# Last three expert pairs worked one after another instead of a tile ahead, and result rows summed on VectorE and by identity products

**Trace summary.** One profiled execution on the slowest core, in us unless ns is written; L12 is line 12 of the kernel. 1 busy time (PEld: TensorE's weight loads), 2 busy tenths in 40 slices (PEclk: granted clock), 3 DMA queues, 4 the chain that ended last, 5 costly groups with the idle time before them and its releaser, 6 DMA issues.

```text
span 664.9 us, 7128 instructions
## 1 busy us (share of the span) xinstructions
PE 591.0 (89%) x2803; PEld 292.3 (44%) x2803; DVE 222.2 (33%) x544; ACT 121.6 (18%) x289; POOL 71.4 (11%) x87
## 2 busy tenths in 40 slices
PE   3999799999999999999999955999978868697992
PEld 2887247445554554444444642333323323232340
DVE  3649798820112221222202361221211111111117
ACT  2320364001632325100001220011100000000010
POOL 9300000300000000000000001111111111110025
PEclk9999799999999999999999975999999989889897
DMA  9928005891101121130694185699999999999957
GB/s 235 242 80 314 13 4 188 97 172 65 63 26 40 63 64 63 64 113 13 239 424 190 64 317 206 276 410 421 419 419 419 418 420 421 420 421 421 386 199 282
DMA packets 47032, 151.46 MB, mean 228 GB/s; under 512 B 6043, under 2 KB 24011, under 8 KB 34704
## 3 DMA queue, kind: packets, MB, share of 16 engines
q1 hardware_dynamic: 39088, 136.32, 53.2%
q0 software_dynamic: 6272, 11.71, 7.6%
q10 hardware_dynamic: 1632, 2.88, 1.4%
HBM read 142.13 MB, written 16.74 MB: 239 GB/s over the span
## 4 chain that ended last, share of the span: by engine, by line
PE 60%; DMA 14%; DVE 12%; SPq 10%; issue 2%; ACT 1%; POOL 0%; POOLq 0%; ACTq 0%; DVEq 0%
PE bank L1474 30%; PE bank L1786 9%; DMA hT<-in_w_expert_up 9%; PE bank L1711 8%; SPq L512 5%; PE bank L1812 4%; DVE slot L1066 3%; SPq L517 3%; SPq L513 2%; DMA xr<-in_x 2%; DVE slot L1073 2%; DMA slot<-expert_rows 1%; PE bank L1769 1%; PE bank L1642 1%; DMA expert_rows<-gates,early 1%
## 5 line engine op out<-in xcount | busy, mean ns | idle before, releaser
L1474 PE MATMUL bank<-hT,ring 128*128 128x512 f32 x256 | 113.1, 597 | 0.0
L1786 PE MATMUL bank<-slot,gates 128*64 128x512 f32 x240 | 79.9, 649 | 19.4 <-DMA ring<-in_w_expert_up 10.4
L1474 PEld LDWEIGHTS bank<-hT,ring 128*128 128x128 f32 x256 | 47.6, 190 | 57.9 <-issue 57.8
L658 POOL DMA_INDIRECT xs<-normed_rows,early x16 | 16.2, 1016 | 404.2 <-DVE early L1374 277.2
L1409 DVE SCALAR_TENSOR_TENSOR gates<-bank,early,gates 128x256 f32<-128x256 f32 x16 | 7.7, 484 | 147.0 <-ACT gates L899 140.8
L1711 PE MATMUL bank<-ring,gates 128*128 128x512 f32 x128 | 55.6, 592 | 0.0
L1786 PEld LDWEIGHTS bank<-slot,gates 128*64 128x64 f32 x240 | 23.2, 149 | 66.6 <-issue 63.7
L1786 PE MATMUL bank<-free,gates 128*64 128x512 f32 x80 | 40.9, 659 | 8.8 <-DMA hT<-in_w_expert_up 8.8
L1474 PE MATMUL bank<-ring,hT 128*128 128x256 f32 x192 | 43.6, 390 | 1.8 <-DMA ring<-in_w_in 1.8
L1474 PE MATMUL bank<-slot,ring 128*128 128x512 f32 x96 | 42.8, 593 | 0.0
L1786 PE MATMUL bank<-hT,gates 128*64 128x512 f32 x80 | 40.9, 659 | 0.0
(11 more groups left out here) (284 smaller groups left out, 676.7 us busy)
## 6 DMA issues: line engine op xcount, KB each, us to landing
slot<-in_w_expert_gate SPq DMA_DIRECT2D x17, 1024.0 KB, 26.9
slot<-in_w_expert_up SPq DMA_DIRECT2D x17, 1024.0 KB, 26.5
slot<-in_w_expert_down SPq DMA_DIRECT2D x17, 1024.0 KB, 29.0
ring<-in_w_in SPq DMA_DIRECT2D x13, 1024.0 KB, 10.1
ring<-in_w_expert_down SPq DMA_DIRECT2D x10, 1024.0 KB, 27.5
free<-in_w_expert_gate SPq DMA_DIRECT2D x5, 1024.0 KB, 25.5
free<-in_w_expert_up SPq DMA_DIRECT2D x5, 1024.0 KB, 29.3
ring<-in_w_expert_gate SPq DMA_DIRECT2D x5, 1024.0 KB, 27.0
```

The costliest lines, as they stand in the source:

```text
L658: pool.indirect_dma_start(xe[:, u % 2, :], None, hrow, bass.IndirectOffsetOnAxis(at, 0), bounds_check=last_token, oob_is_err=False).then_i ...
L1474: ins = pe.matmul(dst, lhsT, rhs, start=(n == 0), stop=(n == len(pairs) - 1))
L1786: ins = pe.matmul(gu[u % 2][r, :], xeT[:, u % 2, k, r], w[h][:, :, k, :], start=(k == 0), stop=(k == KD - 1))
```

**Timings so far.**

| what | value |
|---|---|
| median of 3 runs | 664.72 us |
| the profiled execution: its own time, its span | 666.67 us, 664.9 us |
| PE, DVE, ACT, POOL busy | 591.0, 222.2, 121.6, 71.4 us |
| DMA of the core from 600 to 625 us | 420 to 424 GB/s, share 1.01 to 1.02 |
| DMA of the core from 625 to 635 us, and from 635 to 643 us | 300 GB/s, 112 GB/s |
| `down(12)`: 16 products at L1812 from 605.63 us | 3.65 us |
| granted TensorE clock from 600 to 613 us, and from 613 to 625 us | 0.98, 0.74 |
| last product of `down(14)` begins at | 633 us |
| result loads issued (L583) from | 641.45 us |
| result sums on GpSimd (L686), first begun, last ended | 645.69 us, 659.56 us |
| first store of the output issued (L588) | 649.51 us |

**Computes.**

```python
def hierarchical_moe(x, w_group_router, b_group_router, w_expert_router, b_expert_router,
                     w_gate, w_up, w_down):
    ...
    y = jnp.zeros_like(t)
    for grp in range(N_GROUPS):
        hid = (jax.nn.silu(jnp.einsum('td,edf->tef', t, w_gate[grp]))
               * jnp.einsum('td,edf->tef', t, w_up[grp]))
        y = y + jnp.einsum('tef,efd->td', hid * combine[:, grp, :, None], w_down[grp])
    return y.reshape(bsz, s, d)

def reference(...):
    ...
        x = x + merged @ w_out[layer]
        x = x + hierarchical_moe(rms_norm(x, g_ffn[layer]), ...)
```

**Patch.** From tile 13 on TensorE no longer works a tile ahead: `turn_hidden(12)` and `down(12)` come before `gate_up(13)`, then each tile has its `gate_up`, `turn_tile` of the next, `turn_hidden` and `down`; ScalarE and VectorE follow in the same order. The loads match: the down weights of tile i - 1 are loaded ahead of the gate and up weights of tile i. GpSimd's sums of the result rows are gone. For the first four pieces VectorE adds both result rows one after the other; for the last four it adds the first, and TensorE adds the second to the piece's bank by a product with the identity.

```diff
--- before.py
+++ after.py
@@ -58,6 +58,7 @@
 SLOTS = 4
 ROWS = P // 2
 TILES = NE // 2
+AHEAD = 13
 NR = NGRP + NE
 LIST = 5
 EPS = 1e-6
@@ -405,8 +406,7 @@
         zero_set, rows_zeroed = sem("zero_set"), sem("rows_zeroed")
         last_gate_done = sem("last_gate_done")
         last_gate_in = [sem(f"last_gate{h}_loaded") for h in range(2)]
-        hot_done, half_done, spread_done, y_sum = sem("last_hot_done"), sem("down_half_done"), sem("last_rows_spread"), \
-            sem("result_rows_summed")
+        hot_done, half_done, spread_done = sem("last_hot_done"), sem("down_half_done"), sem("last_rows_spread")
         moe_done, y_in, out_ready, stored = sem("moe_done"), [sem(f"results{n}_in") for n in range(2 * TT)], \
             sem("out_ready"), sem("stored")
 
@@ -561,15 +561,23 @@
             gate_and_up(5, 5, 0)
             down_weights(5, 5, 0)
 
-            for i in range(3, TILES - 1):
+            def tile_gate_and_up(i):
                 for h, s in enumerate(slots_of(*tiles[i])[0]):
                     gate_and_up(s, 2 * i + h, i - 2)
+
+            def tile_down(i):
+                for h, s in enumerate(slots_of(*tiles[i])[0]):
+                    down_weights(s, 2 * i + h, i - 2)
+
+            for i in range(3, AHEAD):
+                tile_gate_and_up(i)
                 if i > 3:
-                    for h, s in enumerate(slots_of(*tiles[i - 1])[0]):
-                        down_weights(s, 2 * i - 2 + h, i - 3)
+                    tile_down(i - 1)
+            for i in range(AHEAD, TILES - 1):
+                tile_down(i - 1)
+                tile_gate_and_up(i)
+            tile_down(TILES - 2)
             last = slots_of(*tiles[-1])[0]
-            for h, s in enumerate(slots_of(*tiles[-2])[0]):
-                down_weights(s, 2 * TILES - 4 + h, TILES - 4)
             for h, s in enumerate(last):
                 sp.wait_ge(gu_done, TILES - 3)
                 sp.dma_start(gu_w[s][:, 0:BLOCK], eg[NE - 2 + h]).then_inc(last_gate_in[h], 16)
@@ -681,10 +689,6 @@
                 if i + 4 < TILES:
                     gather(*tiles[i + 4])
                 scatter(*tiles[i])
-            for n in range(len(pieces)):
-                pool.wait_ge(y_in[n], 16)
-                pool.tensor_tensor(y[n][:, 0, :], y[n][:, 0, :], y[n][:, 1, :], ALU.add).then_inc(y_sum, 1)
-
             def more(n, u, j):
                 gather(n, u)
                 scatter(n, u)
@@ -911,13 +915,18 @@
                 scattered(act, n, u)
                 act.activation(oe[:, u % 2, 512:D], ob[1][:, :], ACT.Copy).then_inc(oe_act, 1)
 
-            for i in range(TILES):
+            for i in range(AHEAD):
                 if i:
                     hidT_out(*tiles[i - 1])
-                if i < TILES - 1:
-                    silu(*tiles[i])
+                silu(*tiles[i])
                 if i:
                     half_out(*tiles[i - 1])
+            hidT_out(*tiles[AHEAD - 1])
+            half_out(*tiles[AHEAD - 1])
+            for i in range(AHEAD, TILES - 1):
+                silu(*tiles[i])
+                hidT_out(*tiles[i])
+                half_out(*tiles[i])
             act.wait_ge(last_gate_done, 1)
             act.wait_ge(hid_done, TILES - 1)
             act.activation(sg, gu[1][:, 0:DE], ACT.Silu).then_inc(silu_done, 1)
@@ -1416,7 +1425,7 @@
                 dve.tensor_copy(oe[:, u % 2, 0:512], ob[0][:, :]).then_inc(oe_dve, 1)
 
             rows_turned(*tiles[0])
-            for i in range(TILES - 1):
+            for i in range(AHEAD):
                 if i == 0:
                     rows_turned(*tiles[1])
                 hidden(*tiles[i])
@@ -1427,14 +1436,19 @@
                     dve.wait_ge(list_set, 1)
                     link(dve.tensor_copy(last_token_of, lst[:, TILES - 1, 0:1]))
                     dve.tensor_scalar(last_hot, tpos, last_token_of, None, ALU.is_equal).then_inc(hot_done, 1)
-            half_out(*tiles[-2])
+            half_out(*tiles[AHEAD - 1])
+            for i in range(AHEAD, TILES - 1):
+                hidden(*tiles[i])
+                rows_turned(*tiles[i + 1])
+                half_out(*tiles[i])
             hidden(*tiles[-1])
             dve.wait_ge(half_done, 1)
             scattered(dve, *tiles[-1])
             dve.tensor_copy(oe[:, 1, 0:512], ob[0][:, :]).then_inc(oe_dve, 1)
             for n, (tt, half) in enumerate(pieces):
-                dve.wait_ge(y_sum, n + 1)
-                link(dve.tensor_tensor(xr[:, tt, half], xr[:, tt, half], y[n][:, 0, :], ALU.add))
+                dve.wait_ge(y_in[n], 16)
+                for c in range(1 if n >= TT else 2):
+                    link(dve.tensor_tensor(xr[:, tt, half], xr[:, tt, half], y[n][:, c, :], ALU.add))
                 dve.wait_ge(spread_done, n + 1)
                 dve.tensor_tensor(xr[:, tt, half], xr[:, tt, half], pb[n][:, :], ALU.add).then_inc(out_ready, 1)
 
@@ -1814,15 +1828,20 @@
                 ins.then_inc(dn_done, 1)
 
             turn_tile(*tiles[0])
-            for i in range(TILES - 1):
+            for i in range(AHEAD):
                 if i:
                     gate_up(*tiles[i], lambda: turn_hidden(*tiles[i - 1]))
                     turn_tile(*tiles[i + 1])
                     down(*tiles[i - 1])
                 else:
                     gate_up(*tiles[0], lambda: turn_tile(*tiles[1]))
-            turn_hidden(*tiles[-2])
-            down(*tiles[-2])
+            turn_hidden(*tiles[AHEAD - 1])
+            down(*tiles[AHEAD - 1])
+            for i in range(AHEAD, TILES - 1):
+                gate_up(*tiles[i])
+                turn_tile(*tiles[i + 1])
+                turn_hidden(*tiles[i])
+                down(*tiles[i])
 
             pe.wait_ge(xt_out, TILES)
             pe.wait_ge(hid_done, TILES - 1)
@@ -1854,8 +1873,11 @@
             pe.wait_ge(hot_done, 1)
             for n, (tt, half) in enumerate(pieces):
                 pe.wait_ge(oe_act if n >= TT else oe_dve, TILES)
-                pe.matmul(pb[n][:, :], last_hot[:, tt * P:(tt + 1) * P], oe[:, 1, half], start=True, stop=True
-                          ).then_inc(spread_done, 1)
+                ins = pe.matmul(pb[n][:, :], last_hot[:, tt * P:(tt + 1) * P], oe[:, 1, half], start=True, stop=n < TT)
+                if n >= TT:
+                    pe.wait_ge(y_in[n], 16)
+                    ins = pe.matmul(pb[n][:, :], ident, y[n][:, 1, :], start=False, stop=True)
+                ins.then_inc(spread_done, 1)
 
             def more(n, u, j):
                 turn_tile(n, u)
```

**Outcome.** Run time stayed within half a per cent, up by 0.42%.

The kernel after takes 668.88 us (median of 10 runs, 667.84 to 670.01); the kernel before, in 10 runs beside it, 665.97 us (664.19 to 668.22). The ratio is 1.0042, with a 95% interval of 1.0024 to 1.0059: by the ratio 2.8 us slower (2.9 us between the medians), where 661.5 us was forecast.

A forecast was written before the change was run, and what follows sets the result against it. Until 625 us the stream of weights (420 GB/s) was taken as the bound, so only work behind the last bytes could shrink: 0.8 us at tile 14 plus 2.4 at the end, 3.2 us, giving 661.5 us, range 659.0 to 664.3.

The forecast's parts named there:

- the last store follows as before: At the end: the last store comes behind VectorE's last operation, forecast at 659.7 us, just as in the kernel before.
- The adds without GpSimd: At the end: VectorE starts at 645.7 us and ends at 659.7 instead of 662.15 us, 2.4 us sooner.
- The order of tiles and loads: Tile 14: down(13)'s weights load first, down(14) ends about 631.5 us (634.3 at dropped clock) against 633.3; 0.8 us gained.
- The way to the other side: Gate_up(13), gate_up(14) at low clock, 3 us late; last loads hit stores; tail gains nothing: about 668 us; slower 0.07.

**Why the prediction was wrong.**

The forecast was 661.5 us, a gain of 3.2 us; measured was a loss of about 2.8 us (668.88 against 665.97 us, ratio 1.0042, interval 1.0024 to 1.0059).

**The main cause.** The identity products make TensorE wait for the result rows, the last of which landed at 656.33 us. Only then does TensorE come to the code for experts with more than 64 rows, which it passes without entering it, and the program ends only when every engine has come to the end of its instructions. In the trace of the old kernel TensorE read that code's count at 646.17 us and was done at 660.69 us, 4.0 us ahead of SyncE; in the new one it read the count at 656.37 us and was done at 667.73 us, 4.1 us behind SyncE, though VectorE had made its last addition at 661.17 us. With that code taken from TensorE alone, the changed kernel took 664.48 us, 4.4 us less, and ended 2.7 us behind its last addition. The same cut in the old kernel gave 1.2 us. And the old kernel, with TensorE made to wait for the last addition by a single small product, took 6.8 us more.

Of the 11.4 us from the read to TensorE's end in the new kernel, two branches over large bodies took 4.24 and 5.47 us, two over empty ones 0.25 and 0.23 us. The Trainium skill, page "Runtime: NRT & Kernel Launch", section "Instruction fetch mechanics", says that a taken branch to a page outside the loaded window makes the engine wait for a fetch by DMA. The trace agrees so far as that in the new kernel a fetch on the instruction queue 8 starts within the first long branch (at 659.18 us) and two within the second (at 663.09 and 663.31 us), and that no such fetch follows the last product where the code is taken out. How much of a branch is waiting for a fetch was not tried, and the records of fetches do not name their engine.

**The step that failed: "the last store follows as before".** The prediction added the usual stretch behind VectorE's last operation and asked of TensorE only whether its products hide behind the loads. They nearly do; the code after them doesn't, and it stood in the sum at nothing. The store itself did follow as before: SyncE's instructions ended 2.5 us behind the last addition in both kernels. But the distance from the last addition to the end of the span was 2.7 us before and 6.8 us after, because TensorE was last.

**The adds without GpSimd, a term of 2.4 us: right in kind, a bit large.** They were to start VectorE earlier and to take 0.7 us each. They did. From the issue of the result loads to the last addition it is 20.7 us before and 19.0 us after, 1.7 us less. Two waits for identity products, 0.85 and 0.43 us, which the prediction had called hidden, are more than the difference. The last result load landed at 656.33 us, near the 656.7 forecast, but the last identity product ended only at 660.37 us: the products stood in a row behind the first one's wait of 2.24 us, and from 653 to 658 us they ran at a granted clock of 0.66 on average. With the new sums alone, in the old order of tiles, the kernel took 668.14 us against 666.59 (ratio 1.0030, interval 1.0019 to 1.0040): the last addition ended 2.0 us sooner than in the old kernel's profile, and the kernel was slower all the same.

**The order of tiles and loads, a term of 0.8 us: nothing measurable.** The term was called halfway between an end of down(14) at 631.5 us and one at 634.3, against 633.3 before; halfway is 632.9 us, a gain of 0.4. With the new order alone the kernel took 666.63 us against 666.59 (ratio 1.0001, interval 0.9991 to 1.0010). As foreseen, the weights of tile 14 came later, but at 620.1 us rather than 618.4, and gate_up ran at full clock behind 0.85 us of idle. The slow start moved to tile 13, which now waited 3.96 us. Down(14) ended at 633.0 us, against 633.3 before (where its last product began at 632.7) and 631.5 forecast for a full clock. The 0.3 us did not reach the end: the scatter of tile 14 took 7.56 us in this trace against 6.49 before, and the result loads began 0.8 us later.

**The way to the other side: right size, wrong reason.** It named 668 us through a low clock for both tiles, result loads that collide with earlier stores, and nothing won at the tail. The time came out near it by luck: tile 14 ran at full clock, the order cost nothing measurable, and the last result load landed 0.8 us earlier than before, not later.

**The sum.** Without TensorE's code behind the last product, the new kernel stands at 0.9967 of the old and the old one at 0.9982; the quotient, 0.9985, is what the change is worth where TensorE's end doesn't count: about 1.0 us gained, of 3.2 forecast. The two ratios were measured apart, each with an interval 0.0013 wide on either side, so this 1.0 us is uncertain by somewhat more than itself; the traces agree with it, as SyncE's instructions end 1.0 us sooner in the new kernel (663.62 against 664.66 us). The code costs 5.0 us in the new kernel (1.0042 less 0.9967) and 1.2 us in the old; 3.8 us more, less the 1.0 us gained, are the 2.8 us lost. In the two profiled executions the same account reads 4.1 us by which TensorE ends behind SyncE, less 1.0 us, and their spans differ by 3.1 us.

**What to carry to other kernels.**

The end of a program is the latest end of all engines, and an engine ends after its skipped branches, not after its last busy instruction. A wait that is put on an engine holds back everything behind it in that engine's instructions, also code that does nothing. Before work is moved onto an engine that had finished early, look in the profile at the distance from each engine's last work to the end, at the instruction queues in the DMA view, and at what code the engine has yet to pass. Where the chain of waits stops several us short of the span, that stretch is part of the time and has an owner.

**What the runs showed of the hardware.**

- A conditional branch of TensorE over a large body that is skipped took 3.96 to 6.66 us, one over an empty body 0.23 to 0.25 us. The two long ones took 6.22 and 6.66 us in the kernel before, while the result loads and stores were under way, and 3.96 and 4.90 us with the late product, where the last store was over 0.5 us after they began. That the fetches wait behind other transfers would explain it; it was not tried.
- From the end of TensorE's last product to the end of the span it was 7.6, 8.9 and 9.9 us in the three kernels where TensorE was last (the one after, the sums alone, the one late product). From the read of the count it was 11.6, 11.2 and 10.7 us: the code starts when the last product's wait is over, and runs beside the products still to be worked. In each of the three a last fetch on queue 8 starts 0.02 to 0.19 us behind the end of the span, and is no part of it.
- One product of 128x128 that no one reads made the program 6.8 us longer at its end, though it took 0.8 us itself: it held back the code behind it.
- The same 512-column product pairs ran at 1.02 us and at 1.92 us within one row of eight, behind 2.24 us of idle: the granted clock was 1.00 from 652 to 653 us, when the engine had resumed, and 0.66 from 653 to 658 us. With the sums alone, after 1.88 us of idle, the pairs stayed at 1.02 us behind a first one of 1.13.
- Cutting code that is never executed gained 1.2 us (0.3 to 2.1) even where the engine's end is hidden. Why is open.
